# Weighted sums of gathered rows in 32 by 32 tiles of TensorE, two slots at a time

## The diff under test

The sum of one slot was four matmuls of 64 by 64 tiles with 512 columns; it becomes sixteen of 32 by 32 tiles with 256 columns, one for each pair of a strip of 32 tokens and a quarter of the channels, and it uses four PSUM banks (0 to 3) where it used two. The diagonal block that ScalarE writes shrinks from 64 to 32 columns. The columns of V are put in another order by the host, and the down products and the adding of the turned sums follow that order. The sums of the sample tokens become four matmuls of their own. In the up and down stages TensorE takes the sums of two slots, then the products that belonged to both, where it took one sum and its products in turn. The index transposes move to banks 6 and 7, and the end of the first block's sum is taken to other places in the order.

```diff
-SUM_BANK = (0, 2, 0)
-TURNED_BANK = (0, 2)
+STRIP = 32
+STRIPS = P // STRIP
+STRIP_COLS = D // STRIPS
+INDEX_BANK = (6, 7)
...
+    t["strip"] = (p[:, None] % STRIP == np.arange(STRIP)[None]).astype(float)
...
-        dg = carve(SLOT, HD)
+        dg = carve(SLOT, STRIP)
...
-                def weighted(k, tt):
+                def strip(n):
+                    return slice(STRIP * n, STRIP * n + STRIP)
+
+                def weighted(k):
 
                     take(e, dg_full[k], 1)
-                    for half in range(2):
-                        for q in range(2):
-                            m = mm(ps[chunk(q ^ half), SUM_BANK[tt] + half, :], dg[chunk(q), k, :], row(k)[chunk(q), D + 512 * half:D + 512 * half + 512],
+                    for turn in range(STRIPS):
+                        for r in range(STRIPS):
+                            c = (r + turn) % STRIPS
+                            at = D + STRIP_COLS * c
+                            m = mm(ps[strip(c), r, 0:STRIP_COLS], dg[strip(r), k, :], row(k)[strip(r), at:at + STRIP_COLS],
                                    start=False, stop=False, skip_group_check=True)
+                    m.then_inc(row_free[k], 1)
...
+                def weighted_samples(k):
+
+                    take(e, dg_full[k], 1)
+                    for c in range(STRIPS):
+                        at = D + STRIP_COLS * c
+                        m = mm(ps[STRIP * c:STRIP * c + NS, 0, STRIP_COLS:2 * STRIP_COLS], dg[:, k, 0:NS], row(k)[:, at:at + STRIP_COLS],
+                               start=False, stop=False, skip_group_check=True)
+                    m.then_inc(row_free[k], 1)
...
-                def close_sum(tt):
-                    mm(bank(SUM_BANK[tt] + 1, 1), nothing, nothing[:, 0:1], start=False, stop=True, skip_group_check=True).then_inc(S("pe_acc"), 1)
+                def close_sum():
+                    mm(bank(STRIPS - 1, 1), nothing, nothing[:, 0:1], start=False, stop=True, skip_group_check=True).then_inc(S("pe_acc"), 1)
...
-                    for s in range(24):
-                        weighted(s % SLOT, 0)
-                        up_products(left + s * n // 24, left + (s + 1) * n // 24)
+                    for s in range(0, 24, 2):
+                        weighted(s % SLOT)
+                        weighted((s + 1) % SLOT)
+                        up_products(left + s * n // 24, left + (s + 2) * n // 24)
...
-                def gate_slots(tt, first=False):
+                def gate_slots(first=False, opens=False):
 
                     for k in range(SLOT):
-                        weighted(k, tt)
+                        if not (opens and k == 0):
+                            weighted(k)
...
+                        if opens and k == 0:
+                            e.wait_ge(S("act_acc"), 1)
+                            open_sum(*range(STRIPS))
+                            weighted(k)
...
-                    for s in range(n):
-                        if s == n - SLOT:
-                            e.wait_ge(S("dve_xa"), 1)
-                            open_sum(0, 1)
-                        weighted(s % SLOT, 1 if s < n - SLOT else 2)
-                        for j, dt in [divmod(m_, KT) for m_ in range(s * DENSE * KT // n, (s + 1) * DENSE * KT // n)]:
+                    for s in range(0, n, 2):
+                        for k in (s % SLOT, (s + 1) % SLOT):
+                            if s < n - SLOT:
+                                weighted(k)
+                            else:
+                                weighted_samples(k)
+                        if s == n - 2:
+                            mm(ps[96:96 + NS, 0, STRIP_COLS:STRIP_COLS + 1], nothing[:, 0:NS], nothing[:, 0:1], start=False, stop=True, skip_group_check=True)\
+                                .then_inc(S("pe_acc"), 1)
+                        for j, dt in [divmod(m_, KT) for m_ in range(s * DENSE * KT // n, (s + 2) * DENSE * KT // n)]:
                             if dt == 0:
                                 take(e, w_full[j % UB], 16)
-                            m = mm(bank(4 + dt // 2, SEQ, SEQ * (dt % 2)), ub[:, j % UB, dt * P:dt * P + P], hd[:, j, :],
+                            at = (2 * (dt % 4) + dt // 4) * P
                             m = mm(bank(4 + dt // 2, SEQ, SEQ * (dt % 2)), ub[:, j % UB, at:at + P], hd[:, j, :],
...
-                    act(dg[:, k, :], C("channel"), ACT.Copy, scale=hgg[:, k:k + 1]).then_inc(dg_full[k], 1)
-
-                def sums_out(tt, nth):
+                    w = STRIP if kind == "strip" else NS
+                    act(dg[:, k, 0:w], C(kind, w), ACT.Copy, scale=hgg[:, k:k + 1]).then_inc(dg_full[k], 1)
...
+                    for n in range(parts):
+                        b = slice(n * STRIPS // parts, (n + 1) * STRIPS // parts)
+                        to = xtok[:, tt, :].rearrange("p (a b) -> p a b", b=STRIP_COLS)[:, b, :]
+                        act(to, ps[:, b, 0:STRIP_COLS], ACT.Copy).then_inc(S("act_acc"), 1)
...
-                    if s in (P + SLOT + 6, P + SLOT + 7):
-                        add_turned(0, s - P - SLOT - 6, 1 + s - P - SLOT - 6)
-                    if s == P + SLOT + 7:
+                    if s in (DOWN_AT - 3, DOWN_AT - 2):
+                        add_turned(0, s - DOWN_AT + 3, s - DOWN_AT + 4)
...
+        uv=np.concatenate([a["peer_u"].reshape(L * EXPERTS, D), a["peer_v"].reshape(L * EXPERTS, 2, 4, P).transpose(0, 2, 1, 3).reshape(L * EXPERTS, D)], 1))
```

More of the change, by code:

```diff
@@ L167 @@
         "sp_out sp_fin sp_dfin dve_ix dve_xa").split()
-ARENA = 22208
+ARENA = 22176
 def build(nc, A, O):
@@ L1036, in open_sum @@
                         mm(bank(b, 1), nothing, nothing[:, 0:1], start=True, stop=False, skip_group_check=True)
-                def close_sum(tt):
-                    mm(bank(SUM_BANK[tt] + 1, 1), nothing, nothing[:, 0:1], start=False, stop=True, skip_group_check=True).then_inc(S("pe_acc"), 1)
+                def close_sum():
+                    mm(bank(STRIPS - 1, 1), nothing, nothing[:, 0:1], start=False, stop=True, skip_group_check=True).then_inc(S("pe_acc"), 1)
                 def turned(tt, half, ready):
                     e.wait_ge(S("act_acc"), ready)
-                    for kt in range(4):
-                        m = e.transpose(ps[:, TURNED_BANK[tt] + half, kt * P:kt * P + P], xtok[:, tt, (4 * half + kt) * P:(4 * half + kt) * P + P], C("ident"))
+                    for n in range(4):
+                        m = e.transpose(ps[:, 4 + half, n * P:n * P + P], xtok[:, tt, (4 * half + n) * P:(4 * half + n) * P + P], C("ident"))
                     m.then_inc(S("pe_xa"), 1)
@@ L1074, in slots_turned @@
                     for n, src in enumerate((ix_f[:, 0, :], ix_f[:, 1, :], gate_f[:, tt, :])):
-                        m = e.transpose(ps[:, 2 + tt, n * P:n * P + P], src, C("ident"))
+                        m = e.transpose(ps[:, INDEX_BANK[tt], n * P:n * P + P], src, C("ident"))
                     m.then_inc(S("pe_step"), 1)
@@ L1102, in down_slots @@
                     n = SAMPLES_AT * SLOT + P - DOWN_AT + SLOT
-                    for s in range(n):
-                        if s == n - SLOT:
-                            e.wait_ge(S("dve_xa"), 1)
-                            open_sum(0, 1)
-                        weighted(s % SLOT, 1 if s < n - SLOT else 2)
-                        for j, dt in [divmod(m_, KT) for m_ in range(s * DENSE * KT // n, (s + 1) * DENSE * KT // n)]:
+                    for s in range(0, n, 2):
[8 more added lines that the diff above has]
+                        for j, dt in [divmod(m_, KT) for m_ in range(s * DENSE * KT // n, (s + 2) * DENSE * KT // n)]:
                             if dt == 0:
                                 take(e, w_full[j % UB], 16)
-                            m = mm(bank(4 + dt // 2, SEQ, SEQ * (dt % 2)), ub[:, j % UB, dt * P:dt * P + P], hd[:, j, :],
+                            at = (2 * (dt % 4) + dt // 4) * P
+                            m = mm(bank(4 + dt // 2, SEQ, SEQ * (dt % 2)), ub[:, j % UB, at:at + P], hd[:, j, :],
                                    start=False, stop=False, skip_group_check=True)
@@ L1114, in down_slots @@
                                 m.then_inc(w_free[j % UB], 1)
-                e.wait_ge(S("act_ps"), 6)
-                open_sum(0, 1)
                 e.wait_ge(S("act_xt"), 2)
@@ L1120, in _ @@
                 up_products(0, LEAD * KT)
+                e.wait_ge(S("act_ps"), 6)
+                e.wait_ge(S("act_xt"), 3)
+                open_sum(*range(STRIPS))
                 up_slots(0, LEAD * KT)
                 up_slots(1)
+                take(e, bank_free[INDEX_BANK[0]], 1)
                 slots_turned(0)
@@ L1126, in _ @@
                 close_banks(4, 5, 6, 7)
-                open_banks(6, 7)
-                gate_slots(0, True)
-                gate_slots(0)
                 slots_turned(1)
[L1131 to L1138, removed]
-                with e.Fori(0, 3) as i:
```

(72 more changed lines are left out.)

## The program it belongs to

```python
def peer_ffn(xn, w_q, keys, U, V):
    ...
    gate = jax.nn.softmax(top, axis=-1)
    kk = PEER_HEADS * PEER_TOPK                      # 128 picks for each token
    def block(args):
        xb, eb, gb = args
        hid = jax.nn.gelu(jnp.einsum('nkd,nd->nk', U[eb], xb).astype(jnp.float32), approximate=False)
        return jnp.einsum('nk,nkd->nd', (hid * gb).astype(xb.dtype), V[eb])
    out = lax.map(block, ...)
x = x + merged @ P['w_out'][l]
x = x + peer_ffn(rms_norm(x, P['ln2_g'][l]), ...)
```

## The kernel as it stood

| | before |
|---|---|
| time, median of three runs | 2160.42 us |
| span of the profiled execution | 2153.5 us |
| TensorE products busy | 2009.5 us (93%) |
| TensorE weight loads busy | 1225.1 us (57%) |
| VectorE busy | 1424.3 us (66%) |
| ScalarE busy | 859.9 us (40%) |
| GpSimd busy | 744.0 us (35%) |
| DMA, mean over the span | 264 GB/s |
| chain that ended last | TensorE 61%, VectorE 19%, issue 8%, DMA 6%, ScalarE 4% |

### Its profile

The page is one execution under the profiler, slowest core; times in us unless marked ns, Lnnn a source line. Parts: engine busy times, 40 slices in busy tenths (PEclk is TensorE's granted clock), DMA queues, the critical chain, the costliest instruction groups (busy, mean ns, idle before and its releaser), DMA issues.

```text
span 2153.5 us, 38184 instructions
## 1 busy us (share of the span) xinstructions
PE 2009.5 (93%) x13140; PEld 1225.1 (57%) x13140; DVE 1424.3 (66%) x3431; ACT 859.9 (40%) x2484; POOL 744.0 (35%) x658
## 2 busy tenths in 40 slices
PE   7998999999999888999999999999999998799997
PEld 6777777864444223544478777888544442234454
DVE  3425556589998998544442345755899989975545
ACT  2221222154455775333332203221554458743333
POOL 0400000035555776455222000000455557754542
PEclk9999999999999999999999999999999999999999
DMA  7330333669999999999853203436799999999995
GB/s 285 118 119 2 122 120 118 251 231 332 336 358 379 366 350 359 369 371 393 330 192 117 100 6 118 148 120 252 274 327 363 371 384 352 366 380 392 370 385 239
DMA packets 121547, 568.77 MB, mean 264 GB/s; under 512 B 42504, under 2 KB 44712, under 8 KB 61864
## 3 DMA queue, kind: packets, MB, share of 16 engines
q0 software_dynamic: 76032, 389.07, 47.8%
q1 hardware_dynamic: 43648, 174.07, 22.3%
q10 hardware_dynamic: 1696, 3.45, 0.4%
HBM read 724.58 MB, written 6.58 MB: 340 GB/s over the span
## 4 chain that ended last, share of the span: by engine, by line
PE 61%; DVE 19%; issue 8%; DMA 6%; ACT 4%; POOL 1%; another core or an unknown queue 0%; SPq 0%; DVEq 0%; ACTq 0%; POOLq 0%
PE ps L1030 13%; PE ps L1111 12%; PE ps L611 10%; PE ps L676 6%; PE ps L1059 4%; DVE arena L2124 4%; PE ps L943 3%; PE ps L957 3%; DMA ring<-in_uv,arena 3%; DMA arena<-in_uv,arena 3%; PE ps L982 2%; DVE arena L2149 1%; DVE arena L2017 1%; DVE arena L2008 1%; PE ps L620 1%
## 5 line engine op out<-in xcount | busy, mean ns | idle before, releaser
L1555 POOL DMA_INDIRECT arena<-in_uv,arena x264 | 339.1, 1284 | 271.2 <-PE ps L1030 223.1
L1555 POOL DMA_INDIRECT ring<-in_uv,arena x264 | 313.8, 1189 | 261.2 <-PE ps L1030 212.7
L2124 DVE SCALAR_TENSOR_TENSOR arena<-ring,arena 128x1024 bf16<-128x1024 f32 x264 | 320.3, 1224 | 119.3 <-DMA ring<-in_uv,arena 113.4
L2124 DVE SCALAR_TENSOR_TENSOR arena<-arena 128x1024 bf16<-128x1024 f32 x264 | 319.5, 1223 | 117.1 <-DMA arena<-in_uv,arena 110.0
L1030 PE MATMUL ps<-arena 64*64 64x512 f32 x2112 | 292.7, 626 | 40.1 <-ACT arena L1447 39.9
L1030 PE MATMUL ps<-ring,arena 64*64 64x512 f32 x2112 | 288.5, 618 | 35.2 <-ACT arena L1447 32.9
L1445 ACT ACTIVATE arena<-arena 128x1 f32<-128x1 f32 x528 | 105.8, 200 | 500.6 <-DVE arena L2124 500.0
L1545 POOL COPY arena<-arena 128x8 uint32 (+1 forms) x66 | 40.9, 620 | 695.8 <-DVEq L2091 695.4
L1111 PEld LDWEIGHTS ps<-hold,ub 128*128 128x128 f32 x1024 | 180.0, 189 | 160.2 <-issue 142.8
L1111 PE MATMUL ps<-hold,ub 128*128 128x256 f32 x1024 | 268.1, 397 | 0.0
L676 PE MATMUL ps<-xn,ring 128*128 128x264 f32 x1024 | 244.5, 397 | 5.0 <-ACTq L1283 3.0
(11 more groups left out here) (452 smaller groups left out, 2421.8 us busy)
## 6 DMA issues: line engine op xcount, KB each, us to landing
ring<-in_w SPq DMA_DIRECT2D x84, 1024.0 KB, 5.0
ub<-in_uv SPq DMA_DIRECT2D x64, 512.0 KB, 7.7
ub<-in_ud SPq DMA_DIRECT2D x48, 512.0 KB, 7.6
hold<-in_ud SPq DMA_DIRECT2D x16, 512.0 KB, 6.1
ring<-in_uv,arena POOLq DMA_INDIRECT x264, 9.1
arena<-in_uv,arena POOLq DMA_INDIRECT x264, 9.4
ub<-in_w SPq DMA_DIRECT2D x4, 1024.0 KB, 8.9
hold<-in_st SPq DMA_DIRECT2D x2, 2048.0 KB
```

Source lines behind the costliest of these rows:

```text
L1555: e.indirect_dma_start(out=row(k), out_offset=None, in_=A["uv"], in_offset=bass.IndirectOffsetOnAxis(ap=ix[:, par, k:k + 1], axis=0), **sk ...
L2124: stt(prod[:, n % 2, :], u, 1.0, xtok[:, tt, :], ALU.mult, ALU.mult, accum_out=hid[:, k:k + 1]).then_inc(S("dve_hid"), 1)
```

## Forecast, written ahead of the run

TensorE was taken to set the down stage's pace, with DMA nearly full; VectorE and DMA limit up, VectorE gate. Gains of 10 us (down) and 11 (up) make 21 per layer, 42 in two: 2160 - 42 = 2118 us, range 2088 to 2152.

## On the chip

Slower: a run takes 0.81% more time than it did.

The change makes the kernel slower: 2179.97 us (median, 2169.63 to 2182.47), against 2161.2 us for the kernel before on the same chip. The ratio is 1.0081, 95% interval 1.0062 to 1.01: a loss of 0.8%, small but clear of the noise. The forecast was 2118 us.

What follows compares the result with a forecast made beforehand.

Steps and rivals of the forecast that it cites:

- TensorE's need: Down stage: a sum falls from about 0.94 us to 0.6 to 0.7, TensorE's slot from 2.51 to 2.1 us.
- what that would pay: Per layer: down stage wins 10 us of 212 through faster DMA, up stage perhaps 11 of 230; 21 us together.
- a margin of 5%: Down stage: DMA goes from about 375 to 395 GB/s, some 5%; with the up stage's gain, 21 us per layer.
- the price of the records: Each sum on TensorE: 32 records for 8; at 0.03 us each 0.96 us, but 0.6 to 0.7 us estimated.
- The strongest counter-case: Small tiles bound by records at 0.03 us or more, paired sums free buffers in bursts, late gathers; near 2175 us; slower: 0.08.
- The gate stages, which were not to move: Gate stage of each layer: held by VectorE, so its time should not change.

## Looking back

### Why the prediction failed

The forecast was 2118 us, faster with a chance of 0.85; the kernel took 2179.97 us, 0.8% slower.

**Right: TensorE's need.** The sum of one slot (a gathered row for each of 128 tokens) was to fall from 1.02 us to 0.6 or 0.7, and a slot of the down stage, where TensorE also multiplies by V, from 2.51 to 2.1. Measured were 0.71 and 2.11 (two slots in 4.21).

**Wrong: what that would pay.** The forecast let DMA go from 375 to 395 GB/s in the down stage (10 us per layer) and the up stage lose 11 us. The down stages took 214.3 and 217.9 us against 215.6 and 214.6, at 386 and 384 GB/s; no run reached 395 in a down stage, the most was 391. In the kernel before TensorE was busy for all of the first one and DMA had a share of 0.99, so a lighter TensorE only waited. With 8.6% of the bytes left out of the changed kernel that stage fell to 201.8 us. In the first up stage, where TensorE also multiplies by U, VectorE was busy 212 us before and after, and the stage rose from 230.5 to 234.4 us, the second from 232.1 to 238.2. That VectorE holds this stage is read from its busy time; no run took work from it. How little there was to win shows in two runs: with the paired order alone in the kernel before, TensorE lighter, 2155.9 us; with twelve of the sixteen tiles of each sum left out, TensorE's busy time down from 2009.5 to 1832 us, 2154.6 us. Both are 0.2 to 0.3% faster than before, against a forecast of 2%. The step that failed is the reading that a fully busy TensorE sets the pace of the down stage and that the other engines leave a margin of 5% (21 us a layer): what the runs showed in its place is hardly any margin that a lighter TensorE could use, about 5 us in the whole program.

**Wrong: the price of the records.** A record is one entry of the trace; a float32 matmul leaves two, and its weight loads two more. The forecast counted the 32 matmul records of a sum (8 before) only as time on TensorE, and put any other cost of their number at nothing. **The main cause of the slowdown is their number**, with that of the weight loads, which no run separates. With nothing changed in the kernel before but each matmul of a sum cut into four of a quarter of the columns, a sum still took 1.03 us, the granted clock was 0.976, and the kernel took 2189.2 us, 1.0132 times before. With four tiles of 512 columns in place of sixteen of 256 in the changed kernel, two sums took longer (1.85 us against 1.42) and the kernel 2158.4 us, no loss that can be measured. The first shows that the records cost 30 us in a kernel without 32 by 32 tiles, without pairs of sums and without a low clock; the 0.01 us more for a sum is at most 5 us of it for 528 sums, an estimate. The second, at 0.9979 to 1.0013 times before, shows that the other parts of the change, among them the wait for the sums' banks in the middle of the gate stage (where the one-hot products place the gates), cost next to nothing in sum. One stage does not fit: in that kernel the second layer's gate stage still took 152.9 us, where it took 148.9 before and 154.3 after, and why stays open.

**How the records cost it, as far as it is seen.** The code queue (q8, of kind instruction) carried 186 packets of 16,384 bytes where it carried 95, in a core whose DMA was 0.91 to 0.99 busy in these stages, and TensorE paused where it had nothing to wait for. The clearest place is the turn of the up stage's loop. The timeline after the change, of ScalarE's writing of the weight of slot 72 (the first of the second turn) and TensorE's sum of it:

```profile
638.02 0.32 ACT L1475 ACTIVATE arena<-const,arena 128x32 f32<-128x32 f32 x1
...
638.48 2.86 PE L1076 MATMUL ps<-xn,ub 128*128 128x256 f32 x12
...
644.83 1.49 PE L1038 MATMUL ps<-ring,arena 32*32 32x256 f32 x64 [3.50 <-remote]
```

The weight was ready at 638.34 us and the products were done at 641.34; the sum began 3.50 us later, behind two code packets that began at 640.5 and 641.3 us, the second of which ended at 643.1. The profile can't name what ended this wait ("remote"). Another pause, of 1.91 us, stands inside a single sum at 787 us. Take the pauses over 0.1 us, in the up, gate and down stages of both layers, that the trace puts down to "issue" or to an unknown queue and not to the weights. They sum up to 4.1 us in the kernel before, 16.1 in the changed kernel, 21.9 in the kernel before with its matmuls cut, and 2.2 and 2.1 in the two that have four tiles per sum, of 256 or of 512 columns. Five pauses in the changed kernel and five in the one with its matmuls cut last 1.3 us or more, 11.6 and 13.6 us together, and each has a code packet under way during it; the kernel before and the two with four tiles have none so long. The losses were 19 and 30 us. But the pauses do not turn into loss one to one: the changed kernel without the pairs of sums has 27.4 us of them and lost 14. So that the code fetches are the way by which the records cost time is argued from where the pauses stand, and not shown; what 1.5 MB of code take from a full DMA (4 us at 386 GB/s, an estimate) and shorter stops were not separated either, and it stays open.

The Trainium skill, in the page "Runtime: NRT & Kernel Launch", section "Instruction fetch mechanics", says that an engine's instructions are refilled in blocks of 16 KiB, 256 instructions, by the sequencer's own DMA queue, mostly hidden, and that a branch to code outside the window waits for a fetch. The trace agrees with the block (packets of 16,384 bytes, 61 bytes a record). The 3.50 us at the loop's turn fit the branch, but the kernel before turns the same loop, with fewer records in it, without such a pause. "Mostly hidden" agrees with the kernel before, with no pause of this kind over 1.1 us, and not with the five long ones of the changed kernel.

**The clock was not the main cause.** It did fall, from 0.985 to 0.941, as TensorE's pauses of over 0.1 us in these stages grew from 71 to 218 us, and that looked like the reason. But the kernel with the lowest clock, 0.926, was faster than before (2154.6 us, twelve of sixteen tiles left out). There TensorE's work still fitted beside VectorE and DMA, though about 322 us of the time ran at 1.2 GHz. And the kernel before with its matmuls cut lost its 30 us at 0.976. Three kernels in which zero matmuls brought the changed kernel's clock back to 0.959, 0.978 and 0.969 took 2205, 2264 and 2213 us; they gave TensorE more to do as well, so by themselves they do not clear the clock. Whether the clock took a part of the changed kernel's 19 us is not shown: no run had that kernel's work and records at the clock of before. The Trainium skill's page "TensorE: Matmul & The Clock Gate", section "HAM oscillation — how this bites in real kernels", warns of idle gaps that drop the clock. The trace agrees that the clock falls with more waits (0.79 in the first gate stage with twelve of sixteen tiles left out, where before it was 0.99); the loss did not follow it.

**The strongest counter-case** named records of 0.03 us or more together with buffers freed in bursts, and gave 2175 us. That the time came near was luck, for the mechanism was not there: records went at 0.022 us, and the paired order alone made the kernel before 0.2% faster. The gate stages, which were not to move, grew by 5.5 and 5.4 us in the executions shown.

### What to carry to other kernels

A busy engine with the chain running through it promises a gain only as far as the next engine has room: look for a stage in which the rival (here DMA at 0.99, VectorE at 212 of 230 us) would have to go faster than it ever does in the profile. When matmuls are cut into smaller tiles, count the instructions as well as the columns; in this kernel, largely unrolled and beside a gather that fills the DMA, some 25,000 more TensorE records cost about 1% of the time even where each group of them took no longer than before. And a fallen clock beside a longer time is no proof: find a run with the low clock and without the suspected cost, as here the one with twelve of sixteen tiles left out, since work that is added to raise the clock costs time of its own.

### What the runs showed of the hardware that was not expected

- Sixteen 32 by 32 tiles of 256 columns in float32 took 0.71 us for 32 records, 0.022 us each, against 1.02 us for four 64 by 64 tiles of 512.
- TensorE can stop in the middle of a group of matmuls that wait for nothing, for 1.8 to 2.0 us, and for 3.5 us at the turn of a loop, with packets on the code queue beside it.
- TensorE spent about 320 of 2159 us at 1.2 GHz in the kernel with twelve of the sixteen tiles of each sum left out, and it was still 0.3% faster than the kernel before, which spent about 66 us there.
- Zero matmuls meant to keep the clock up made the changed kernel 25 to 84 us slower.
